# Feed-forward up projection on the residual without its norm factor, the factor put on in PSUM

## The diff under test

The up projection takes residual times gain, not yet divided by the root mean square. ScalarE forms the high part of it straight from the residual, VectorE the low part in between the operations that form the residual. The squares' sum for norm 2 is taken on TensorE behind the first gate tile, into bank 3. VectorE multiplies each projected bank by the factor in place in PSUM, and the low part of the next weight tile stands between that multiplication and the taps. ScalarE's tap scale waits for the multiplied bank.

```diff
@@ -268,6 +268,7 @@
         conv_ready = sem("conv_ready")
         out1_ready = sem("out1_ready")
         zeros_ready = sem("zeros_ready")
+        ffn_normed = sem("ffn_normed")
         ffn_mid = sem("ffn_mid")
         ffn_scaled = sem("ffn_scaled")
         ffn_conv_g = sem("ffn_conv_g")
@@ -516,7 +517,7 @@
             return n % RING
 
 
-        X_NORM0, X_MIX, X_NORM2, X_NORM4, X_BRANCH, X_MERGED, X_RAW5, X_NORM5 = range(8)
+        X_NORM0, X_MIX, X_RAW2, X_NORM4, X_BRANCH, X_MERGED, X_RAW5, X_NORM5 = range(8)
         B_V = B_EXP + NE
 
         branch_in = lambda q: conv_y[:, 2 * q:2 * q + 2, N_META:T2] if q < 2 else mid[:, 2 * q - 4:2 * q - 2, :]
@@ -854,10 +855,8 @@
                     pe.wait_ge(out1_ready, m - 3)
                 project(slot, psum[:, m % 4, 0:TX], TX, first=None if m else X_MIX).then_inc(tiles_used, 1)
             norm_pe(1, TX, 4)
-            norm_pe(2, TX, 0)
-
-
             pe.wait_ge(zeros_ready, 1)
+            pe.wait_ge(norm_mean, 2)
             zero_y()
 
             def ffn_up(j, k0, i=None):
@@ -868,7 +867,9 @@
                         pe.wait_ge((ffn_conv_g, ffn_conv_u)[half], i * 2 + (j + 1))
                     else:
                         pe.wait_ge((ffn_conv_g, ffn_conv_u)[half], j + 1)
-                    project(slot, psum[:, bank, 0:TX], TX, first=X_NORM2 if j + half == 0 else None).then_inc(tiles_used, 1)
+                    project(slot, psum[:, bank, 0:TX], TX, first=X_RAW2 if j + half == 0 else None).then_inc(tiles_used, 1)
+                    if j + half == 0:
+                        norm_pe(2, TX, 3)
 
             def ffn_down(j, k0, i=None):
                 slot = tile_split(pe, B_FFN + k0, i)
@@ -876,6 +877,7 @@
                 return down(slot, j % 2)
 
             ffn_up(0, 0)
+            pe.wait_ge(norm_mean, 3)
             with pe.Fori(0, (NF - 2) // 2) as i:
                 for s in range(2):
                     ffn_up(s + 1, 2 + 3 * s, i)
@@ -1332,7 +1334,15 @@
             def low_norm(s, width):
                 low_x(s, lambda q: sq[:, 2 * q:2 * q + 2, 0:width])
 
-            def norm_post(n, y, width, bank, gain):
+            def raw_low(k, gain):
+                if k % 2 == 0:
+                    dve.wait_ge(high_part, 4 * X_RAW2 + k // 2 + 1)
+                ins = dve.scalar_tensor_tensor(out=x_lo[:, k, 0:TX], in0=hx1[:, k, :], scalar=colv(gain, k, k + 1),
+                                               in1=x_hi[:, k, 0:TX].bitcast(F32), op0=ALU.mult, op1=ALU.subtract)
+                if k % 2:
+                    ins.then_inc(x_split, 1)
+
+            def norm_post(n, y, width, bank, gain, raw=None):
                 norm_scale(n, width, bank)
                 step(dve.tensor_tensor(y, y, rms[:, 0:width].unsqueeze(1).to_broadcast([P, KD, width]), ALU.mult))
                 for k in range(KD):
@@ -1340,6 +1350,12 @@
                                                    in1=hx1[:, k, :], op0=ALU.mult, op1=ALU.add)
                     if k % 2:
                         ins.then_inc(norm_out, 1)
+                        if raw is not None and k >= 3:
+                            raw_low(k - 3, raw)
+                            raw_low(k - 2, raw)
+                if raw is not None:
+                    raw_low(KD - 2, raw)
+                    raw_low(KD - 1, raw)
 
             dve.wait_ge(brow_sum, 1)
             dve.tensor_copy(brow[0:N_HEADS, :], psum[0:N_HEADS, 7, :]).then_inc(brow_ready, 1)
@@ -1461,13 +1477,10 @@
             low_x(X_MIX, lambda q: mix[:, 2 * q:2 * q + 2, :])
             for m in range(KD):
                 split_low(dve, B_OUT1 + m + 2)
-            norm_post(1, y1, TX, 4, "mix_post")
-            norm_pre(2, hx1, TX, 0, "ffn_pre")
-            low_norm(X_NORM2, TX)
-
-
             dve.sem_inc(ffn_conv_g, 2)
             dve.sem_inc(ffn_conv_u, 2)
+            norm_post(1, y1, TX, 4, "mix_post", "ffn_pre")
+
 
             def ffn_dve(j, i=None):
                 def trips(per, v):
@@ -1479,7 +1492,15 @@
                 dve.tensor_copy(taps[:, par, :], src).then_inc(ffn_taps, 1)
                 dve.wait_ge(ffn_taps, trips(2, j + 1))
                 for half, done in ((0, ffn_conv_g), (1, ffn_conv_u)):
-                    split_low(dve, B_FFN + (3 * j + 1 if j else 2) + half, i)
+                    first = j + half == 0 and i is None
+                    if first:
+                        split_low(dve, B_FFN + 2)
+                        norm_scale(2, TX, 3)
+                    u = psum[:, 2 * par + half, 0:TX]
+                    dve.wait_ge(tiles_used, trips(BODY, B_FFN + (3 * j - 1 + half if j else half) + 1))
+                    dve.tensor_tensor(u, u, rms[:, 0:TX], ALU.mult).then_inc(ffn_normed, 1)
+                    if not first:
+                        split_low(dve, B_FFN + (3 * j + 1 if j else 2) + half, i)
                     dve.wait_ge(ffn_scaled, trips(4, 2 * j + half + 1))
                     c = ffn_c[:, par, half, :]
                     for back in (1, 2):
@@ -2100,9 +2121,13 @@
                 act.activation(sq[:, m, 0:TX], psum[:, m % 4, 0:TX], ACT.Square).then_inc(norm_squares, 1)
                 act.activation(y1[:, m, :], psum[:, m % 4, 0:TX], ACT.Copy).then_inc(out1_ready, 1)
             norm_root_act(1, TX)
+            for k in range(KD):
+                if k % 2 == 0:
+                    act.wait_ge(norm_out, k // 2 + 1)
+                ins = act.activation(x_hi[:, k, 0:TX], hx1[:, k, :], ACT.Copy, scale=colv("ffn_pre", k, k + 1))
+                if k % 2:
+                    ins.then_inc(high_part, 1)
             norm_act(hx1, TX, lambda q: act.wait_ge(norm_out, q + 1))
-            norm_root_act(2, TX)
-            high_norm(X_NORM2, 1, TX)
 
 
             def ffn_act(j, i=None):
@@ -2114,7 +2139,9 @@
                 act.wait_ge(ffn_taps, trips(2, j + 1))
                 for half in range(2):
                     split_high(act, B_FFN + (3 * j + 1 if j else 2) + half, i)
-                    act.wait_ge(tiles_used, trips(BODY, B_FFN + (3 * j + half if j else half + 1)))
+                    if j + half == 0 and i is None:
+                        norm_root_act(2, TX)
+                    act.wait_ge(ffn_normed, trips(4, 2 * j + half + 1))
                     act.activation(ffn_c[:, par, half, :], psum[:, 2 * par + half, 0:TX], ACT.Copy,
                                    scale=taps[:, par, 3 * half + 2:3 * half + 3]).then_inc(ffn_scaled, 1)
                 act.wait_ge(ffn_conv_g, trips(2, j + 3))
@@ -2138,7 +2165,7 @@
             act.wait_ge(meta_loaded, 16)
             norm_act(hx[:, :, :], T2, lambda q: act.wait_ge(norm_out, 4 + q + 1))
             norm_root_act(4, T2)
-            high_norm(X_NORM4, 2, T2)
+            high_norm(X_NORM4, 1, T2)
             act.wait_ge(pads_zeroed, 1)
 
             def low_rank_out(n):
@@ -2284,7 +2311,7 @@
                 if m == 1:
                     norm_root_act(5, TX)
             act.wait_ge(tiles_used, B_Q + 16)
-            high_norm(X_NORM5, 3, TX)
+            high_norm(X_NORM5, 2, TX)
             for n in range(2):
                 for qt in range(2):
                     for b in range(2):
```

## The computation

```python
x = x + rms_norm(y, norm_mix_post[l])
h = rms_norm(x, norm_ffn_pre[l])              # x / rms(x) * gain
gu = causal_dwconv(h @ w_ffn_up[l], ffn_conv_w[l])   # three taps over tokens, per channel
g, up = jnp.split(gu, 2, axis=-1)
y = (jax.nn.gelu(g, approximate=True) * up) @ w_ffn_down[l]   # D_FF = 2816
x = x + rms_norm(y, norm_ffn_post[l])
```

## Baseline

| what | before |
|---|---|
| time, median of 3 runs (lowest to highest) | 1670.78 us (1668.89 to 1671.48) |
| profiled execution: time, span | 1659.64 us, 1657.5 us |
| PE, PEld busy | 1551.3 us (94%), 1417.1 us (85%) |
| DVE, ACT, POOL busy | 1081.6 us (65%), 828.4 us (50%), 379.1 us (23%) |
| stretch 207.00 to 233.50 us: PE, DVE, ACT busy | 16.41, 15.20, 9.42 us |
| stretch 250.16 to 422.40 us: PE, DVE, ACT, POOL busy | 172.24, 134.79, 92.62, 48.07 us |
| granted clock in these two stretches | 0.87, 1.00 |

### Its profile

How to read it: one execution, slowest core, us unless ns; L and a number is a source line. 1 busy time by engine, 2 the same in 40 slices (tenths; PEclk the granted TensorE clock), 3 DMA queues, 4 the chain that set the end, 5 groups by cost and what they waited for, 6 DMA issues and landing times.

```text
span 1657.5 us, 32668 instructions
## 1 busy us (share of the span) xinstructions
PE 1551.3 (94%) x11824; PEld 1417.1 (85%) x11824; DVE 1081.6 (65%) x1792; ACT 828.4 (50%) x1431; POOL 379.1 (23%) x168
## 2 busy tenths in 40 slices
PE   5997879999598889888999999999999999999998
PEld 4975669999498889778999999999999888888886
DVE  3426457787657866466549898799999544444444
ACT  3435445555364422144456656666666444444444
POOL 1210112222014300012224324312122222222222
PEclk9997989999899988689999999999999999999999
DMA  6730226665234400024545556544444565666664
GB/s 231 237 117 1 65 64 189 180 185 180 76 115 135 132 3 1 3 91 151 179 133 187 171 174 187 177 141 135 142 129 139 162 184 187 188 189 190 189 188 143
DMA packets 66233, 234.89 MB, mean 142 GB/s; under 512 B 8200, under 2 KB 9240, under 8 KB 66160
## 3 DMA queue, kind: packets, MB, share of 16 engines
q1 hardware_dynamic: 65760, 232.31, 45.2%
q0 software_dynamic: 400, 1.59, 0.3%
HBM read 232.80 MB, written 1.06 MB: 141 GB/s over the span
## 4 chain that ended last, share of the span: by engine, by line
PE 74%; DVE 15%; ACT 5%; issue 5%; POOL 1%; DMA 0%; DVEq 0%; SPq 0%; ACTq 0%; POOLq 0%
PE psum L667 36%; PE psum L1274 22%; PE psum L1240 3%; PE psum L992 3%; DVE big L1496 3%; DVE w_lo L510 3%; DVE big L1534 2%; DVE big L1486 2%; ACT w_hi L496 2%; PE psum L655 2%; PE psum L1069 1%; PE psum L983 1%; PE psum L725 1%; PE psum L832 1%; PE psum L1074 1%
## 5 line engine op out<-in xcount | busy, mean ns | idle before, releaser
L667 PE MATMUL psum<-x_hi,w_hi 128*128 128x256 f32 (+1 forms) x2192 | 635.4, 290 | 37.2 <-DVE x_lo L1329 16.5
L667 PE MATMUL psum<-x_lo,w_hi 128*128 128x256 f32 (+1 forms) x2192 | 625.7, 285 | 0.0
L667 PE MATMUL psum<-x_hi,w_lo 128*128 128x256 f32 (+1 forms) x2192 | 622.0, 284 | 0.0
L510 POOL TENSOR_TENSOR w_lo<-ring,w_hi 128x1024 fp32r<-128x1024 f32 x141 | 349.0, 2475 | 1164.6 <-ACT w_hi L496 1164.6
L496 ACT ACTIVATE w_hi<-ring 128x1024 fp32r<-128x1024 f32 x424 | 445.5, 1051 | 92.6 <-PE psum L667 76.1
L667 PEld LDWEIGHTS psum<-x_hi,w_hi 128*128 128x128 f32 x2192 | 418.6, 191 | 47.3 <-issue 31.5
L510 DVE TENSOR_TENSOR w_lo<-ring,w_hi 128x1024 fp32r<-128x1024 f32 x283 | 353.0, 1248 | 157.5 <-ACT w_hi L496 154.1
L667 PEld LDWEIGHTS psum<-x_hi,w_lo 128*128 128x128 f32 x2192 | 421.5, 192 | 0.0
L667 PEld LDWEIGHTS psum<-x_lo,w_hi 128*128 128x128 f32 x2192 | 419.4, 191 | 1.5 <-issue 1.4
L1957 DVE TENSOR_TENSOR h_lo<-big,h_hi 128x256 fp32r<-128x256 f32 x128 | 69.3, 542 | 163.1 <-ACT h_hi L2350 163.1
L1274 PE MATMUL psum<-w_hi,h_hi 128*128 128x512 f32 x512 | 160.9, 395 | 0.0
(11 more groups left out here) (283 smaller groups left out, 1782.2 us busy)
## 6 DMA issues: line engine op xcount, KB each, us to landing
ring<-experts SPq DMA_DIRECT2D x256, 512.0 KB, 3.6
ring<-w_ffn SPq DMA_DIRECT2D x66, 512.0 KB, 3.6
ring<-w_in SPq DMA_DIRECT2D x46, 512.0 KB, 3.6
ring<-w_mid SPq DMA_DIRECT2D x24, 512.0 KB, 3.5
ring<-w_out SPq DMA_DIRECT2D x16, 512.0 KB, 3.8
ring<-w_q SPq DMA_DIRECT2D x16, 512.0 KB, 4.2
big<-w_cmp SPq DMA_DIRECT2D x8, 512.0 KB, 5.2
big<-bias_rows POOLq DMA_DIRECT2D x1, 1536.0 KB, 8.8
```

The lines of the kernel that those rows point to most:

```text
L510: eng.tensor_tensor(w_lo[:, n % RING, :], ring[:, n % RING, :], w_hi[:, n % RING, :].bitcast(F32), ALU.subtract).then_inc(low_ready2 if n ...
L667: mm = pe.matmul(dst, w[:, slot, k * P:(k + 1) * P], x[:, k, t0:t0 + width], start=(n == 0), stop=(n == 3 * len(chunks) - 1))
```

## A guess before measuring

It took TensorE, busy throughout the trips, and a nearly as long loop of VectorE, ScalarE and GpSimd as bounds; 21 trips of 0.6 to 1.0 us, less 5 at the entry, made 8 to 16 us slower: 1681 us, between 1664 and 1692.

## On the chip

The edit cost 0.83% of the run time.

| | before | after |
|---|---|---|
| time, median (lowest to highest), 13 runs each | 1663.49 us (1657.83 to 1673.86) | 1677.54 us (1675.09 to 1681.42) |
| ratio, 95% interval | | 1.0083 (1.0065 to 1.0102) |
| profiled execution: time, span | 1659.64, 1657.5 us | 1675.09, 1673.3 us |

A forecast was written before the change was run, and what follows sets the result against it.

The forecast's parts named there:

- The loop of the other engines is nearly as long as TensorE's trip.: Feed-forward trips: TensorE is busy throughout an 8.58 us trip, the other engines' loop is nearly as long; ScalarE waits 0.36 us.
- The first multiplication fits into idle time.: Each feed-forward trip: the first added VectorE operation, some 0.45 us, fits into idle time.
- The second moves the loop by 1.0 us, or 0.6 us if the gate product came ahead of GpSimd.: Each trip: second multiplication waits for the first half's taps until 308.34, so second tap scale begins near 308.85, not 307.84.
- GpSimd starts about 0.1 us ahead of the gate product, so the product stays held.: Each trip: the collision of GpSimd's 2.40 us weight split with the gate product, 2.08 us long, stays.
- The entry gives 5 us, not the 11 by which the projection starts earlier.: Feed-forward entry: projection starts near 222 us, not 233.51, but the factor's sum queues behind the first tile; about 5 us gained.
- Sum: 8 to 16 us, 10 the likeliest.: Whole kernel: 21 trips of 0.6 to 1.0 us, 13 to 21 us, less 5: 8 to 16 us slower.
- 1681 us.: Whole kernel: predicted time, between 1664 and 1692 us; slower was given 0.65.

## Afterwards

### Why the prediction was right

The main cause: in each of the feed-forward trips the second in-place multiplication stands in VectorE's program behind the first half's taps, and a loop of VectorE, ScalarE and GpSimd, which already took as long as TensorE's work, runs through it. That loop is so long because the gate product is held until GpSimd's weight split has ended. The trip went from 8.61 to 9.30 us, 20 trips cost 13.82 us, and the new entry gave back 3.92 us. With only the second multiplication left out the trip was 8.61 us; with only the first left out it stayed 9.30 us; with both kept and the gate product's first input and its result moved from SBUF to PSUM, which ended the hold, it was 8.53 us.

- *The loop of the other engines is nearly as long as TensorE's trip.* Right, and the loop was even the longer of the two by a little. In the trip read before the change ScalarE waited for TensorE only 0.36 us, ahead of the second tap scale, and TensorE's profile showed no wait. That small wait, and not TensorE's busy time, said how much could be added off its path. With the gate product no longer held, TensorE was busy for all of a trip of 8.53 us, 0.08 us less than before the change, so the two limits were within 0.1 us of each other.
- *The first multiplication fits into idle time.* Right: leaving it out changed nothing but VectorE's idle time, 1.28 in place of 0.81 us.
- *The second moves the loop by 1.0 us, or 0.6 us if the gate product came ahead of GpSimd.* Right in kind, too large in size. Counted from the start of the small copy that opens a trip, the second tap scale moved from 307.84 - 304.76 = 3.08 us to 311.90 - 307.94 = 3.96 us, by 0.88 us and not 1.0. Without the 0.36 us of waiting for TensorE the first stretch was 2.72 us long, so the new work lengthened it by 1.24 us and the wait took up 0.36 of them. Behind it, GpSimd started 1.80 us after the tap scale in place of 1.98, since the gelu's input had long been there. 0.88 less 0.18 is 0.70, and the trip grew by 0.69 us.
- *GpSimd starts about 0.1 us ahead of the gate product, so the product stays held.* Right: 0.23 us ahead, and the product took 2.45 us. With the gelu and the hidden block in PSUM it started 0.22 us behind GpSimd, took 0.43 us, the trip fell to 8.53 us, and the kernel took 0.9945 (0.9925 to 0.9965) of the time before, with all of the added work in it. This agrees with the Trainium skill, SBUF — State Buffer, section "Who interferes with whom": "A DVE instruction with two SBUF inputs contends with a GpSimd instruction that reads SBUF". The product with one input in PSUM was not held here.
- *The entry gives 5 us, not the 11 by which the projection starts earlier.* Right in kind, 1.1 us too large. The projection did start 11.05 us earlier (11.40 in place of 22.45 us behind the sum of norm 1), and 3.92 us were left. The factor is what holds the first taps, and its sum of squares waits for the first projected tile: it starts 17.14 us behind the sum of norm 1 in place of 10.17, and root and a reciprocal of 1.76 us still follow it. The sum itself took 3.47 us in place of 5.47, which gave 2 us back: before the change TensorE stood idle for 6.7 us ahead of it and the granted clock in it was 0.68, now it follows matmuls at once and the clock was 1.00. With the trips changed alone the stage was 3.28 us longer than with the whole change, which is the entry's worth measured the other way.
- *Sum: 8 to 16 us, 10 the likeliest.* The stage grew by 10.25 us. The timed medians differ by 14.05 us, with an interval of 0.65 to 1.02%, 10.8 to 17.0 us. What lies between 10.25 and 14.05 us isn't settled. The instructions ahead of the stage and behind it are the same in all six kernels profiled, and yet took 211.06 to 218.37 us and 1226.0 to 1231.7 us; that scatter is as large as the remainder. Ahead of the stage it goes with the granted clock: 0.89 to 0.90 in the four executions that took 211 to 214 us, 0.85 in the two that took 218 us. No run shows that the change of the trips has a part in it.
- *1681 us.* That this came within 3.5 us of the measured 1677.54 us is in part luck. It added 10 us to the 1670.78 us known then; over 13 runs the kernel before took 1663.49 us, and the change added 14.05. The start was 7.3 us too high and the difference 4 us too small.

### What to carry to other kernels

Before adding work to an engine that isn't the bottleneck, read how long the loop through it waits for the bottleneck: here 0.36 us in the trip read was the room for work ahead of the second tap scale, though VectorE was busy only 134.79 of 172.24 us. Work that lands in a wait costs nothing (the first multiplication), the same work behind it costs its place in the program, and an early start at a stage's entry is paid once while a longer trip is paid in each. And look for the operation that takes several times its usual length whenever another engine works: moving one of its operands out of SBUF was worth more (9.30 to 8.53 us a trip) than not adding the work at all (8.61 us).

### What the runs showed of the hardware

- A VectorE copy of 128x6 numbers within SBUF took 0.17 us, and 0.86 to 0.99 us when it began while GpSimd's weight split ran (20 trips): in the kernel with the gelu in PSUM it began at 314.61 and ended at 315.52 us, GpSimd at 315.49 us. So an operation with a single input from SBUF was held too.
- With a semaphore step in VectorE's own program in place of the second multiplication, ScalarE started 0.32 to 0.33 us before the tap operation ahead of the step had ended, in all 20 trips (313.34 against 313.66 us in one), whereas the multiplication at the same place let ScalarE go only after it had ended (started 311.44, took 0.42, ScalarE at 311.90 us).
- The same instructions ahead of the stage took between 211.06 and 218.37 us in six profiled executions, at a granted clock between 0.90 and 0.85; the 7.3 us between them are half of the whole effect of 14.05 us.
